# Rotary halves swapped by transfers instead of a matrix multiplication, and two pooled-branch evictions moved to ScalarE, in an encoder layer on 8 cores

### What is the reference?

```python
D_MODEL, SEQ, HEAD_DIM, N_HEADS, POOL_WIDTH, D_FF = 1024, 2048, 64, 24, 512, 2816
ATTN_GROUPS = ((128, 1), (512, 4), (2048, 16))   # (window, dilation), 8 heads each

def apply_rope(x, cos, sin):                     # x: (B, S, H, 64)
    rot = concatenate([-x[..., 32:], x[..., :32]], axis=-1)
    return x * cos + rot * sin

h = rms_norm(x, norm_mix_pre)
u_pool, q, k, v, g_pool, g_attn = split(h @ w_in)
y_pool = pool_mixer(u_pool, w_pool_grp, pool_scale) @ w_pool_br  # window means, group matmul, channel scale
q, k = apply_rope(q), apply_rope(k)
outs, lses = dilated_window_attention of each head group
y_attn = (sum over groups of softmax(lses) * outs) @ w_attn_br
mix = (sigmoid(g_pool) * y_pool + sigmoid(g_attn) * y_attn) @ w_out
x = x + rms_norm(mix)
x = x + rms_norm((silu(h2 @ w_ffn_gate) * (h2 @ w_ffn_up)) @ w_ffn_down)   # h2 = rms_norm(x)
```

### Which lines change?

The matmul "rot" is gone. DVE now writes block * sin to `ks` (bf16, sign folded into rows 64 to 127 of the sine table) and block * cos to `kc` (float32) in SBUF, which frees the bank; two transfers of 64 rows, issued by SP, put the halves of `ks` exchanged into `ksw`; and DVE adds `kc` and `ksw`. There are three buffers of each. The columns of the query and key weights are ordered on the host so that the halves to swap lie 64 rows apart. Keys are made before queries in a unit; their sums go to one tile `KA`, and four transfers of 32 rows bring them from there to `KT`, whose other halves stay zero. `kc` takes the place of half of the weight ring, so weights of a unit are loaded two units ahead instead of four. In the pooled branch, the copies `u_out` and the scalings `mix` run on ACT.

```diff
     def qk_step(self, u, m, tb):
...
-        self.number("qs", (u, m, tb))
-        self.dve.append(("sin", u, m, tb))
-        self.dve.append(("cos", u, m, tb))
+        n = len(self.blocks)
+        self.flush_tag(("add", n - 3))
+        self.blocks.append((u, m, tb))
+        self.number_of[(u, m, tb)] = n
+        self.dve.append(("sin", n))
+        self.dve.append(("cos", n))
+        self.sp.append(("swap", n))
+        if m == 0 and tb == 1:
+            self.sp.append(("keys", u))
         self.made[("u", u)] += 1
...
+        at = self.charge("dve", 0.69) + 3.0 / 0.2155
+        self.free_at[k] = self.charge("dve", 0.69)
+
+        def add():
+            self.dve.append(("add", n))
+            self.added[n] = len(self.added) + 1
+            done = self.charge("dve", 0.8, at) + (4.6 / 0.2155 if m == 1 else 0.0)
+            self.unit_done[u] = max(self.unit_done.get(u, 0.0), done)
...
+        self.later(at, add, ("add", n))
+        if m == 0 and tb == 3:
+            self.pool.append(("w_qk", u + 2) if u + 2 < 12 else ("w_gt", u - 10))
...
-            return [self.qk_step(u, m, tb) for m in range(2) for tb in range(4)]
+            return [self.qk_step(u, 1 - m, tb) for m in range(2) for tb in range(4)]
...
-        qs = [bfv(O_C1 + 1280 + i * 256, 256) for i in range(3)]
+        kc = [f32v(O_WR + 2048 + i * 512, 512) for i in range(3)]
+        ks = [bfv(o, 256) for o in (O_WR + 3584, O_WR + 3840, A + 38912)]
+        ksw = [bfv(O_C1 + 1024 + i * 256, 256) for i in range(3)]
+        KA = bfv(O_C1, 1024)
...
-                elif kind == "rot":
-                    _, u, mq, tb = step
-                    e.wait_ge(*taken(("qk", u, mq, tb)))
-                    q = plan.order_of[("qs", (u, mq, tb))] % 3
-                    e.matmul(where(step), lhsT=rotR, rhs=qs[q], start=False, stop=True,
-                             skip_group_check=True).then_inc(full(step)[0], 1)
...
                     if first_of_unit(i):
-                        for s, v in latest([("rot", u, m, tb) for m in range(2) for tb in range(4)]):
-                            e.wait_ge(s, v)
-                        if u < 4:
-                            e.wait_ge(zero_done, 2 * u + 2)
+                        e.wait_ge(rope_done, max(plan.added[plan.number_of[(u, 0, tb)]] for tb in range(4)))
+                        e.wait_ge(keys_in, 64 * (u + 1))
...
+                elif kind == "u_out":                                   # ScalarE
...
+                    e.activation(out=u2[g % 2][:, i:i + 2, :], in_=where(key)[:, 0:256].rearrange("p (i f) -> p i f", i=2),
+                                 func=AF.Copy).then_inc(taken(key)[0], 1)
+                elif kind == "mix":
...
+                    e.activation(out=mixedT[:, g, tb * 512:(tb + 1) * 512], in_=where(key), func=AF.Copy,
+                                 scale=psc[:, g:g + 1]).then_inc(taken(key)[0], 1)
...
                     if n >= 3:
+                        e.wait_ge(swapped[n % 3], 32 * (n // 3))
+                    e.tensor_tensor(out=ks[n % 3], in0=where(("qk", u, m, tb)), in1=sinT[tb], op=ALU.mult).then_inc(ks_done, 1)
                 elif kind == "cos":
...
+                    if n >= 3:
+                        e.wait_ge(rope_done, plan.added[n - 3])
+                    e.tensor_tensor(out=kc[n % 3], in0=where(key), in1=cosT[tb], op=ALU.mult).then_inc(taken(key)[0], 1)
+                elif kind == "add":
+                    n = step[1]
+                    u, m, tb = plan.blocks[n]
+                    e.wait_ge(swapped[n % 3], 32 * (n // 3 + 1))
...
+                    to, of = rotated(n)
+                    e.tensor_tensor(out=to, in0=of[0], in1=of[1], op=ALU.add).then_inc(rope_done, 1)
...
+            for kind, at in plan.sp:                                    # SyncE
+                if kind == "swap":
+                    n = at
+                    e.wait_ge(ks_done, n + 1)
+                    if n >= 3:
+                        e.wait_ge(rope_done, plan.added[n - 3])
+                    for p in (0, 64):
+                        e.dma_start(out=ksw[n % 3][64 - p:128 - p, :], in_=ks[n % 3][p:p + 64, :]).then_inc(swapped[n % 3], 16)
+                elif kind == "keys":
+                    u = at
+                    e.wait_ge(rope_done, max(plan.added[plan.number_of[(u, 1, tb)]] for tb in range(4)))
...
+                    for p in range(0, 128, 32):
+                        h = (p // 32) % 2
+                        e.dma_start(out=KT[u % 4][h][p:p + 32, :], in_=KA[p:p + 32, :]).then_inc(keys_in, 16)
```

More of the change, by code:

```diff
@@ L19 @@
 POOL_R = (1, 2, 4, 8)
-ARENA_WORDS = 52900
+ARENA_WORDS = 52992
 _CACHE = {}
@@ L77, in __init__ @@
         self.n_order = defaultdict(int)
+        self.blocks = []
+        self.number_of = {}
+        self.added = {}
         self.start()
@@ L108, in start @@
                        [(4 * (n2 // 2) + 8, 1, n2, self.v_step(1, n2)) for n2 in range(8)] +
-                       [(max(4 * (n % 4) + 9, 17), 2, n, self.qk_step(0, n // 4, n % 4)) for n in range(8)],
+                       [(max(4 * n + 9, 17), 2, n, self.qk_step(0, 1, n)) for n in range(4)] +
+                       [(22, 2, n, self.qk_step(0, 0, n)) for n in range(4)],
                        key=lambda r: r[:3])
@@ L151, in flush_held, with flush_tag @@
             self.held.pop(0)[1]()
[L153 to L165, removed]
+    def flush_tag(self, tag):
+        while any(t[2] == tag for t in self.held):
+            self.flush_held(self.held[0][0])
     def bank(self):
@@ L170, in bank @@
             self.n_bank += 1
-            while any(t[2] == k for t in self.turning):
-                self.flush_turns(1)
-            return k
[L174 to L177, removed]
+            return k
+        k = min((k for k in self.banks if k not in self.open_bank), key=lambda k: self.free_at.get(k, 0.0))
         self.stall(self.free_at.get(k, 0.0))
@@ L192, in run @@
             self.clock += took
-            self.flush_turns()
+            self.flush_held(self.now())
         return True
@@ L204, in qk_step @@
                 yield 1.0
[L205 to L207 removed]
+        n = len(self.blocks)
[7 more added lines that the diff above has]
+            self.sp.append(("keys", u))
         self.made[("u", u)] += 1
[L209 to L210 removed]
         self.open_bank.remove(k)
[L212 to L213 removed]
+        at = self.charge("dve", 0.69) + 3.0 / 0.2155
[5 more added lines that the diff above has]
+            self.unit_done[u] = max(self.unit_done.get(u, 0.0), done)
+            if n == 95:
+                self.pool += [("w_gt", 2), ("w_gt", 3)]
+        self.later(at, add, ("add", n))
+        if m == 0 and tb == 3:
+            self.pool.append(("w_qk", u + 2) if u + 2 < 12 else ("w_gt", u - 10))
         yield 1.0
@@ L244, in u_step @@
                         yield 0.25
-            self.dve.append(("u_out", g, q, h))
+            self.act.append(("u_out", g, q, h))
             self.open_bank.remove(k)
-            self.free_at[k] = self.charge("dve", 0.42)
+            self.free_at[k] = self.charge("act", 0.42)
             if h == 0:
@@ L276, in grp_step @@
         self.pe.append(("grp", g, tb))
-        self.free_at[k] = self.charge("dve", 0.74)
-        self.dve.append(("mix", g, tb))
+        self.free_at[k] = self.charge("act", 0.6)
+        self.act.append(("mix", g, tb))
         yield 1.0
@@ L300, in scores @@
             assert self.run(1.0, lambda: self.pick(i))
-        if any(t[0][0] == u for t in self.turning):
-            self.flush_turns(1000)
+        for n in range(len(self.blocks)):
+            if self.blocks[n][0] == u:
+                self.flush_tag(("add", n))
         self.stall(self.unit_done.get(u, 0.0))
@@ L336, in values @@
             h = jp * 2 + hh
-            while any(t[2] == c for t in self.held):
-                self.flush_held(self.held[0][0])
+            self.flush_tag(("close", c))
             self.act.append(("den", h, c))
@@ L529, in sems @@
             return [sem("%s%d" % (name, i)) for i in range(n)]
+        ks_done = sem("ks_done")
+        swapped = sems("swapped", 3)
+        rope_done = sem("rope_done")
+        keys_in = sem("keys_in")
         filled = sems("filled", 8)
@@ L729, in _ @@
                     key = step[:4]
[L730 removed]
+                    s = (u % 2) * 2 + mq
                     if c == 0:
@@ L734, in _ @@
                         if tb == 0:
-                            e.wait_ge(w_in[s], 16 * (u // 4 + 1))
-                        if u == 0 and mq == 0:
+                            e.wait_ge(w_in[s], 16 * (u // 2 + 1))
+                        if u == 0 and mq == 1:
                             e.wait_ge(*taken(("tr", 4 * tb + 2)))
@@ L950, in _, with rotated @@
                     m.then_inc(full(key)[0], 1)
-        def rotated(u, m, tb, h):
+        def rotated(n):
+            u, m, tb = plan.blocks[n]
             g = UNITS[u][1]
[L955 to L960, removed]
```

(104 more changed lines are left out.)

19 lines of the change are left out of this document (6 added, 13 removed).

### What does the profiler show before the change?

One profiled execution on the slowest core, in us unless ns is written; L12 is line 12 of the kernel. 1 busy time (PEld: TensorE's weight loads), 2 busy tenths in 40 slices (PEclk: granted clock), 3 DMA queues, 4 the chain that ended last, 5 costly groups with the idle time before them and its releaser, 6 DMA issues.

```text
span 1118.7 us, 20082 instructions; the slowest of 8 cores (1115.8 to 1118.7 us)
## 1 busy us (share of the span) xinstructions
PE 1080.8 (97%) x6896; PEld 587.8 (53%) x6896; DVE 458.6 (41%) x657; ACT 467.8 (42%) x894; POOL 281.7 (25%) x709
## 2 busy tenths in 40 slices
PE   3999999999999999999999999999999999999997
PEld 2857565558755785444444444444444444444443
DVE  4742546643257454443437777211111122222222
ACT  4635466666576566222226888211111111222221
POOL 6624466675365662001000000211111000000000
PEclk9999999999999999999999999999999999999999
DMA  9851211121131306516005541644445210333321
GB/s 238 185 87 20 39 21 20 20 39 21 20 59 19 59 3 96 112 20 94 1 1 193 202 152 57 95 76 76 76 76 81 42 29 1 113 114 113 112 95 57
DMA packets 31778, 82.04 MB, mean 73 GB/s; under 512 B 4000, under 2 KB 4256, under 8 KB 31552
## 3 DMA queue, kind: packets, MB, share of 16 engines
q0 software_dynamic: 18768, 36.31, 20.6%
q1 hardware_dynamic: 12912, 44.44, 12.3%
HBM read 100.27 MB, written 16.78 MB: 105 GB/s over the span
## 4 chain that ended last, share of the span: by engine, by line
PE 84%; ACT 6%; issue 3%; DVE 3%; DMA 2%; POOL 1%; ACTq 0%; SPq 0%; DVEq 0%; POOLq 0%
PE ps L701 48%; PE ps L948 14%; PE ps L769 6%; PE ps L838 3%; PE ps L893 2%; PE ps L899 2%; PE ps L781 2%; ACT arena L1087 2%; DMA arena<-x 2%; PE ps L744 2%; PE ps L862 1%; PE ps L866 1%; DVE arena L1292 1%; PE ps L870 1%; DVE arena L1287 1%
## 5 line engine op out<-in xcount | busy, mean ns | idle before, releaser
L701 PE MATMUL ps<-arena 128*128 128x512 bf16 x2944 | 674.1, 379 | 1.4 <-ACT arena L1014 0.8
L701 PEld LDWEIGHTS ps<-arena 128*128 128x128 bf16 x2944 | 284.5, 98 | 321.2 <-issue 3.9
L1415 POOL TENSOR_SCALAR_AFFINE_SELECT arena<-arena 128x128 bf16<-128x128 bf16 (+2 forms) x576 | 186.7, 359 | 127.7 <-ACT arena L1037 127.0
L948 PE MATMUL ps<-arena 128*128 128x512 bf16 x704 | 152.1, 379 | 0.0
L1318 DVE TENSOR_TENSOR arena<-ps,arena 128x512 bf16<-128x512 f32 x76 | 52.6, 692 | 207.5 <-PE ps L701 206.8
L1137 ACT ACTIVATE arena<-ps 128x512 f32<-128x512 f32 x76 | 45.4, 597 | 212.9 <-PE ps L701 212.9
L1192 DVE TENSOR_TENSOR arena<-ps,arena 128x512 bf16<-128x512 f32 x96 | 66.3, 691 | 145.9 <-PE ps L701 145.3
L1037 ACT ACTIVATE arena<-ps 128x448 bf16<-128x448 f32 (+1 forms) x160 | 91.0, 569 | 71.7 <-PE ps L838 69.3
L948 PEld LDWEIGHTS ps<-arena 128*128 128x128 bf16 x704 | 68.9, 98 | 83.1
L1362 POOL DMA_DIRECT2D arena<-w_fg x22 | 12.2, 554 | 369.3 <-PE ps L701 369.3
L769 PE MATMUL ps<-arena 128*128 128x256 bf16 x768 | 96.4, 279 | 1.2 <-ACT arena L1014 1.2
(11 more groups left out here) (86 smaller groups left out, 828.8 us busy)
## 6 DMA issues: line engine op xcount, KB each, us to landing
arena<-x SPq DMA_DIRECT2D x32, 512.0 KB, 5.9
y<-arena SPq DMA_DIRECT2D x31, 512.0 KB, 2.9
arena<-y SPq DMA_DIRECT2D x16, 512.0 KB, 4.4
arena<-w_qk POOLq DMA_DIRECT2D x24, 256.0 KB, 5.0
arena<-w_fg POOLq DMA_DIRECT2D x22, 256.0 KB, 5.1
arena<-w_fu POOLq DMA_DIRECT2D x22, 256.0 KB, 5.9
arena<-w_fd POOLq DMA_DIRECT2D x11, 512.0 KB, 7.9
arena<-w_gt POOLq DMA_DIRECT2D x16, 256.0 KB, 4.7
```

The costliest lines, as they stand in the source:

```text
L701: m = e.matmul(where(key), lhsT=lhs, rhs=rhs, start=(c == 0), stop=(c == 7))
L948: m = e.matmul(where(key), lhsT=hid[f][:, i * 128:(i + 1) * 128], rhs=Wd[:, f, HALF[half]], start=(f == 0), stop=(f == NF - 1))
L1415: m = e.affine_select(out=v, in_=v, pattern=pattern, compare_op=ALU.is_ge, fill=nought, base=base, channel_multiplier=slope)
```

### How fast was the old version?

| what | value |
|---|---|
| time, median of 3 runs | 1119.26 us (1119.09 to 1119.65) |
| time of the profiled execution; its span | 1120.31 us; 1118.7 us |
| busy: PE, ACT, DVE, POOL | 1080.8, 467.8, 458.6, 281.7 us |
| chain that ended last: PE, ACT, DVE, DMA | 84%, 6%, 3%, 2% |
| from 100 to 400 us, busy: PE, ACT, DVE, POOL | 291.9, 186.7, 145.9, 170.9 us |
| granted clock from 100 to 400 us | 1.00 |

### What was predicted before the run?

The prediction took PE to set the pace beside attention, where queries and keys are made. From 1119.3 us it took 20.7 for the rot matmuls and added 3, for about 1102 us, range 1095 to 1114.

### What happened to the run time?

The edit cost 5.0% of the run time.

The changed kernel takes 1175.42 us (median, 1173.98 to 1179.18) against 1119.45 us: 1.0504 times the time before, 95% interval 1.0479 to 1.0530. It is 56 us slower. The profiled execution has a span of 1172.5 us. PE is busy for 1074.1 us of it (92%), ACT 416.1, DVE 511.5, POOL 324.2 us.

A forecast was written before the change was run, and what follows sets the result against it.

The forecast's parts named there:

- The gain: Where queries and keys are made: removing 96 rot matmuls from PE, 0.215 us each, saves 20.7 us, all on the path.
- DVE's load stays off the path: In the middle stretch beside attention, DVE comes to about 65% busy with the 96 added sums, still below PE.
- 16 x 0.35 = 5 us at most: Dense run of the first two units: three DVE passes of 0.69 us against 1.73 us of matmuls, partly hidden by free banks.
- The sum's duration: Each of 96 sums added on DVE priced as the addition out of SBUF, 693 ns, 66 us in all.
- Swaps and key transfers were taken as hidden: Swaps of 2 to 3 us hidden by three buffers, except sometimes before a unit's first scores: 1 to 2 us.
- The rival case of the prediction: In 12 units PE waits for last sum and key transfer, DVE for late swaps: 1133 us; slower given 0.10.

### Why was the prediction wrong?

**The main cause.** Taking 96 matmuls from PE did give 22.8 us, but the work that replaced them cost 78.8 us. The 96 sums on VectorE (DVE) cost 39.9 us of it: with the sum and all new transfers left out the kernel took 1096.57 us, with the sum alone put back 1136.43 us. That step made DVE's work for a block of 512 tokens 0.77 us longer, from 1.66 to 2.43 us. The transfers cost the other 39.0 us: 16.2 us when the swaps were put back (1152.65 us), 22.8 us when the key transfers were (1175.42 us).

**The gain was sized right.** The prediction gave a rot matmul 0.215 us in the pipeline, not its 379 ns, and all 96 of them 20.7 us. The kernel without rot, sums and transfers was 22.8 us faster than the kernel before, with the moved evictions, keys first and the shorter weight ring in the figure; what each of these is worth was not separated.

**The step that failed: that DVE's load stays off the path.** The prediction said that DVE at some 65% in the mean is "still below PE", and allowed "16 x 0.35 = 5 us at most" for the first two units. The mean was near (183.5 of 300 us, 61%), but it was the wrong thing to compare. Blocks come in dense stretches all through attention, not only in the first two units; in such a stretch of the kernel without transfers PE delivered one in 1.95 us and DVE needed 2.39 us for its three passes. DVE works in order, so every block behind, every freed bank and every finished unit comes later, until PE stops. Not 5 but 39.9 us was the price.

**The sum's duration was taken from a row of another form.** 693 ns was that of an addition that reads unstrided SBUF. The sums took 1047 ns in the mean, since queries and two thirds of the keys are read in another column order. Made unstrided they took 712 to 719 ns, and the kernel lost 18.2 us less without transfers, 14.3 us less with them. The copies that did this reordering before read PSUM: on ACT they took 596 ns, the same as its other copies of that size, and DVE's 20 copies of key halves 681 to 694 ns in all three orders, so the price of the strides was not to be seen there. In the changed kernel sums of keys of the first group, read in order, took 0.68 us in the median; those of the second group, in steps of 4 elements, 1.08; those of queries, in steps of 16, 1.09. The Trainium skill ("SBUF — State Buffer", "Door 1: The DMA port swizzle", the note on cachelines) says that each access that crosses to a new 16-byte line pays a penalty. The trace agrees: with a step of 4 elements, where the float32 input meets a new line with every element, the sum took 1.08 us and not 0.68. The same note counts 4 float32 as a stride that is still free, which these 1.08 us contradict; the measurement decides. Which of the sum's two inputs costs the time was not separated.

**Masks on POOL slowed down, which was not foreseen.** The 128x128 mask took 365 ns before, 362 without the sum, 396 with unstrided sums and 447 with strided ones. The Trainium skill ("SBUF — State Buffer", "Who interferes with whom") says that a DVE instruction with two SBUF inputs contends with a GpSimd instruction that reads SBUF. The runs agree: the sums have two SBUF inputs, while the strided product with the cosine in the kernel without sums, with one input in PSUM, took 973 ns and left the masks at 362. How much of the 39.9 us goes through the masks and how much through DVE's own time was not separated; in the kernel with the sums but without transfers PE waited 16.7 us for POOL and 17.4 us for DVE, before 2.3 and 1.5.

**Swaps and key transfers were taken as hidden, for 1 to 2 us.** Their durations were judged well in the median (2.0 and 3.2 us), their price was not: 39.0 us. A block's own sum must wait for its swap and everything on DVE waits behind it, and three buffers did not hide that, since DVE takes its steps in order. The median also hid the late ones: 61.4 of the 65.6 us that DVE waited for swaps fell on swaps that were in flight beside a load of weights, and 66 of those 89 took more than 3 us, against 3 of the other 103. With the key transfers left out that stayed so (33.6 of 37.4 us). The prediction did not ask what else the transfers would meet; that the weight loads cause the delay is argued, as no run moved them. Four key transfers in front of a swap in the same queue took 3.4 us to issue, and the swap behind them, beside two weight loads, landed after 5.7 us. Giving the key transfers to ACT cut DVE's waits for transfers from 65.6 to 37.2 us, but the time stayed at 1177.24 us, since PE then waited 27.8 us for ACT.

**A stop costs more than it lasts.** After a stop of 8.1 us PE took 0.39 us for matmuls that take 0.21, for 5.4 us (granted clock 0.55, so mostly its level of 1.2 GHz). The granted clock from 85 to 435 us fell from 1.00 to 0.92 as PE's waits grew from 9.8 to 66.4 us. The rival case of the prediction, waits at a unit's first scores and late swaps at 1133 us, named part of the mechanism, but neither DVE's third pass nor the clock, and was given 1 chance in 10.

### What carries over to other kernels?

An engine that is at 60% in the mean can still set the pace in every run of dense work: compare its time for one unit of work with the rate at which the pacing engine delivers that unit, in that stretch. When work is moved to an engine that takes its steps in order, price the move with a row of the same form, same memories and same strides, and count a wait for a transfer as a stop of everything behind it. Judge the landing of a transfer not by the median but beside the loads that will be in flight with it. When a change replaces one instruction by several, leave them out one by one: such a staircase tells the price of each in its order, here four of about 20 us; the strides, priced with all transfers in place, came to 14.3 instead of 18.2 us.

### What did the runs show of the hardware?

- Reading SBUF with strides is what costs DVE time, in steps of 4 elements as much as of 16: the 128x512 sum took 1.08 to 1.09 us strided and 0.68 us plain, and the product that read its cosines with strides from SBUF, and the bank in the same order, took 973 ns in the mean. The strided reads of PSUM cost nothing in the kernel before, neither on ACT (596 ns) nor on DVE (681 to 694 ns).
- Sums with both inputs in SBUF slowed the masks on POOL from 362 to 396 ns, strided ones to 447 ns; products with one input in PSUM did not.
- Swaps of 64 KB landed after 2.0 us in the median, but 66 of the 89 in flight beside a weight load took more than 3 us, up to 7.5, against 3 of the other 103.
- Issuing a transfer held SP and ACT for 0.6 us in the median, SP for up to 2.0 us; four in a row before an eviction are a stop of 2.4 us.
